# Forget gates, the fourth pair and the unused block number in the second kind of layer

**Profile.** The page is one execution under the profiler, slowest core; times in us unless marked ns, Lnnn a source line. Parts: engine busy times, 40 slices in busy tenths (PEclk is TensorE's granted clock), DMA queues, the critical chain, the costliest instruction groups (busy, mean ns, idle before and its releaser), DMA issues.

```text
span 1494.3 us, 21705 instructions
## 1 busy us (share of the span) xinstructions
PE 1446.4 (97%) x7095; PEld 1203.2 (81%) x7095; DVE 942.6 (63%) x1120; ACT 783.3 (52%) x1012; POOL 105.1 (7%) x111
## 2 busy tenths in 40 slices
PE   5999999999999999999999999999999999999997
PEld 4787888888778888887888888888778888888885
DVE  5565655445755655445678878764456788787544
ACT  5574644345664444445666546544366765465442
POOL 0213000001212000000220000000002200000000
PEclk9999999999999999999999999999999999999998
DMA  7543555464433655555344566555553545666541
GB/s 278 194 140 115 172 194 193 144 205 163 154 128 111 228 190 175 169 198 179 114 164 148 190 225 197 179 192 192 172 180 113 177 151 175 224 197 196 190 149 43
DMA packets 174070, 257.74 MB, mean 172 GB/s; under 512 B 8765, under 2 KB 91919, under 8 KB 173839
## 3 DMA queue, kind: packets, MB, share of 16 engines
q1 hardware_dynamic: 170432, 249.95, 50.6%
q10 hardware_dynamic: 3535, 6.51, 1.4%
HBM read 255.39 MB, written 1.05 MB: 172 GB/s over the span
## 4 chain that ended last, share of the span: by engine, by line
PE 53%; issue 40%; POOL 3%; DVE 2%; ACT 1%; DMA 1%; ACTq 0%; DVEq 0%; POOLq 0%
PE bank L492 13%; PE bank L494 13%; PE bank L493 13%; PE bank L954 4%; PE bank L526 3%; POOL stat L2118 2%; PE bank L953 2%; PE bank L649 1%; PE bank L632 1%; PE bank L606 1%; DMA crows<-in_conv_rows 1%; PE bank L509 1%; PE bank L510 1%; PE bank L511 0%; PE bank L623 0%
## 5 line engine op out<-in xcount | busy, mean ns | idle before, releaser
L1512 DVE TENSOR_TENSOR w_lo<-w_raw,w_hi 128x2048 fp32r<-128x2048 f32 (+1 forms) x251 | 547.6, 2187 | 221.3 <-ACT w_hi L1019 218.5
L1019 ACT CAST w_hi<-w_raw 128x2048 fp32r<-128x2048 f32 (+1 forms) x251 | 455.9, 1825 | 226.1 <-PE bank L494 204.4
L492 PE MATMUL bank<-w_hi,hT 128*128 128x512 f32 (+1 forms) x1056 | 419.1, 397 | 7.7 <-DVE w_lo L1512 6.1
L494 PE MATMUL bank<-w_hi,hT 128*128 128x512 f32 (+1 forms) x1056 | 411.8, 390 | 0.0
L493 PE MATMUL bank<-w_lo,hT 128*128 128x512 f32 (+1 forms) x1056 | 411.1, 389 | 0.0
L492 PEld LDWEIGHTS bank<-w_hi,hT 128*128 128x128 f32 x1056 | 199.0, 188 | 48.4 <-DVE w_lo L1512 6.5
L494 PEld LDWEIGHTS bank<-w_hi,hT 128*128 128x128 f32 x1056 | 198.8, 188 | 41.5
L493 PEld LDWEIGHTS bank<-w_lo,hT 128*128 128x128 f32 x1056 | 199.2, 189 | 38.1
L954 PE MATMUL bank<-hT,w_hi 128*128 128x512 f32 x512 | 178.2, 396 | 0.4 <-DVE sum L2061 0.4
L2118 POOL TENSOR_TENSOR stat<-stat,cst 128x2 f32<-128x2 f32 (+3 forms) x23 | 56.9, 2475 | 1155.6 <-DVE stat L1561 1015.3
L953 PE MATMUL bank<-hT,w_lo 128*128 128x256 f32 x448 | 125.2, 279 | 0.0
(11 more groups left out here) (261 smaller groups left out, 1637.5 us busy)
## 6 DMA issues: line engine op xcount, KB each, us to landing
w_raw<-in_w_gate SPq DMA_DIRECT2D x108, 512.0 KB, 3.9
w_raw<-in_w_up SPq DMA_DIRECT2D x108, 512.0 KB, 4.5
w_raw<-in_w_down SPq DMA_DIRECT2D x104, 512.0 KB, 4.4
w_raw<-in_w_in SPq DMA_DIRECT2D x88, 512.0 KB, 4.3
w_raw<-in_w_out SPq DMA_DIRECT2D x16, 512.0 KB, 4.1
w_raw<-in_w_branch SPq DMA_DIRECT2D x32, 256.0 KB, 3.0
w_raw<-in_w_o SPq DMA_DIRECT2D x16, 512.0 KB, 4.6
bgate<-in_b_gate ACTq DMA_DIRECT2D x16, 256.0 KB, 3.3
```

The lines of the kernel that those rows point to most:

```text
L492: pe.matmul(o, hi[:, kt, rows_of(r)], w_hi[:, s, j, 0:cols], start=begin, stop=False)
L494: mm = pe.matmul(o, lo[:, kt, rows_of(r)], w_hi[:, s, j, 0:cols], start=False, stop=end)
L1019: act.copy(w_hi[:, s, 0:kts, :], w_raw[:, s, 0:kts, :]).then_inc(hi_ready, 1)
L1512: dve.tensor_tensor(w_lo[:, s, 0:kts, :], w_raw[:, s, 0:kts, :], w_hi[:, s, 0:kts, :].bitcast(F32), ALU.subtract).then_inc(lo_ready, 1)
```

**Starting point.**

| | us |
|---|---|
| median of 3 runs | 1498.7 (1497.16 to 1499.43) |
| profiled execution | 1496.12, span 1494.3 |
| TensorE matmuls busy | 1446.4 (97%) |
| VectorE busy | 942.6 (63%) |
| ScalarE busy | 783.3 (52%) |
| GpSimd busy | 105.1 (7%) |

**Reference program.**

```python
h = rms_norm_2(x, g_mix)
(a_q, a_k, a_v, b_qlat, b_kvlat, b_krope,
 c_q, c_k, c_v, c_f, d_val, d_gate) = jnp.split(h @ w_in, split_points, axis=-1)
out_a = chunk_band_attention(heads(a_q, 4), heads(a_k, 4), heads(a_v, 4), rel_bias)
q = (rms_norm_2(b_qlat, g_q_lat) @ w_uq)        # latent product U0
kv = (rms_norm_2(b_kvlat, g_kv_lat) @ w_ukv)    # latent product U1
...
log_f = jax.nn.log_sigmoid(c_f + b_forget)      # the forget gates
f_cum = jnp.cumsum(log_f, axis=1)
out_c = block_causal_attention(heads(c_q, 4), heads(c_k, 4), heads(c_v, 4), 1, f_cum)
...
gates = jax.nn.sigmoid(h @ w_gate + b_gate).reshape(b, s, 4, D_MODEL)   # G0 to G7
x = x + jnp.sum(gates * proj, axis=2) @ w_o                             # proj: B0 to B7
hf = rms_norm_2(x, g_ffn)
x = x + jnp.square(jax.nn.relu(hf @ w_up)) @ w_down
```

**Modification.** Three things are changed in the second kind of layer. The subtraction that ends the forget gates (`lf`) is done by VectorE at the end of step 10 and no longer in the piece of step 11. The turn of the fourth pair (`turn_head(3)`) and its copy by ScalarE move from the piece after U0 to the piece after U1. The block number left out is now the one between U0 and U1 and no longer the last of the layer: U0's eviction counts for two, and U1 opens on the same pair of banks as U0.

```diff
--- before.py
+++ after.py
@@ -459,7 +459,7 @@
                 sp.wait_ge(lo_ready, q.next("slab"))
                 sp.sem_inc(slab_in[s], 32)
 
-            sp.wait_ge(acc_free, 2 + DEPTH * BLOCKS1 + DEPTH * BLOCKS2 - 2)
+            sp.wait_ge(acc_free, 2 + DEPTH * BLOCKS1 + DEPTH * BLOCKS2 - 1)
             sp.dma_start(gfin[:, :], bcast(t["g_final_2"], 0, D)).then_inc(x_in, 16)
             sp.wait_ge(out_ready, 1)
             sp.dma_start(out.rearrange("b (r p) d -> p (b r) d", p=P), outrow[:, :, :]).then_inc(out_done, 16)
@@ -882,8 +882,8 @@
                     pe.wait_ge(pool_ready, q.next("pool"))
                     pe.wait_ge(dve_ready, q.next("dve"))
                     turn_head(2)
+                    yield
                     turn_head(3)
-                    yield
                     yield from heads(4, 12)
                     turn_branch(2)
                     yield
@@ -924,6 +924,8 @@
                     elif name[0] == "U":
                         pe.wait_ge(turn_free, group["latents"] + 2)
                         product(open_block(), lat_hi, lat_lo, ((0, 1), (2,))[n], (384, 512)[n], True, True)
+                        if n == 0:
+                            q.next("blk")
                     else:
                         pe.wait_ge(turn_free, group["branch", n // 2] + 2)
                         at = OUT_OF[n // 2]
@@ -986,7 +988,6 @@
                         slab_product(a, hid2T_hi, hid2T_lo, range(4 * n, 4 * n + 4), NB, n == 0, n == 7)
                         if b == 1 and n == 1:
                             turn_added(skip=1)
-                q.next("blk")
 
 
         @block.scalar
@@ -1297,14 +1298,15 @@
 
                     act.wait_ge(turn_free, q.now("turn") + 1)
 
-                def take_block(dst, cols, scales, n):
+                def take_block(dst, cols, scales, n, blocks=1):
 
                     used(n)
                     a = block_of()
                     act.wait_ge(acc_free, q.now("blk") + 1)
                     for r in range(R):
                         ins = act.activation(dst(r), a[r][:, 0:cols], ACT.Copy, scale=scales[r])
-                    ins.then_inc(acc_free, 1)
+                    ins.then_inc(acc_free, blocks)
+                    q.next("blk", blocks - 1)
 
                 def load_gate_bias(u):
                     act.dma_start(bgate[:, u % 2, :], bcast(
@@ -1419,7 +1421,7 @@
                     if n == 0:
                         act.wait_ge(rstd_ready, q.next("rstd"))
                     dst = (lambda r: qB[:, r].rearrange("p h d -> p (h d)"), lambda r: kvB[:, r, :])[n]
-                    take_block(dst, (384, 512)[n], lat[n], 1)
+                    take_block(dst, (384, 512)[n], lat[n], 1, 2 - n)
 
                 def gate(u):
                     used(2)
@@ -1923,8 +1924,6 @@
                     q.next("turn", 2)
                     yield
                     yield from heads(0, 4)
-                    dve.wait_ge(act_done, done + 2)
-                    dve.tensor_tensor(lf, z, a8, ALU.subtract).then_inc(dve_ready, 1)
                     normalise(0)
 
                     b = next_turn()
@@ -1937,8 +1936,9 @@
                     dve.tensor_copy(cqa[:, :, :, HD + 1], one).then_inc(dve_ready, 1)
                     yield
                     lo_of(obT_lo[0][:, :, :], obT_hi[0][:, :, :])
-                    q.next("turn", 2)
-                    yield
+                    q.next("turn")
+                    yield
+                    q.next("turn")
                     yield from heads(4, 12)
                     lo_of(obT_lo[1][:, :, :], obT_hi[1][:, :, :])
                     yield
@@ -1999,6 +1999,7 @@
                     if n == 0:
                         root()
                     others(1)
+                    q.next("blk", 1 - n)
 
                 def gate(u):
                     used(2)
@@ -2050,6 +2051,9 @@
                     if s >= TAPS_FROM:
                         for _ in range(TAPS_EACH):
                             next(convolution, None)
+                    if s == 10:
+                        dve.wait_ge(act_done, done + 2)
+                        dve.tensor_tensor(lf, z, a8, ALU.subtract).then_inc(dve_ready, 1)
                 assert next(attention, None) is None and next(convolution, None) is None
                 take_x1(l * 16 + 40)
 
@@ -2069,14 +2073,14 @@
                     dve.tensor_tensor(hid2T_lo[:, bass.ds(at, 2), :], sum2[j % 2][:, :, :],
                                       hid2T_hi[:, bass.ds(at, 2), :].bitcast(F32), ALU.subtract).then_inc(hid_lo, 1)
 
-                def add_down(b, signals=1):
+                def add_down(b):
 
                     a = block_of()
                     for r in range(R):
                         ins = dve.scalar_tensor_tensor(x[:, r, b * NB:(b + 1) * NB], a[r][:, :],
                                                        stat[:, S_X2 + r:S_X2 + r + 1],
                                                        x[:, r, b * NB:(b + 1) * NB], ALU.mult, ALU.add)
-                    ins.then_inc(acc_free, signals)
+                    ins.then_inc(acc_free, 1)
 
                 splits(1)
                 hold(dve)
@@ -2096,8 +2100,7 @@
                 take_model((2, 3), l * 16 + 48, skip=1)
                 splits(6)
                 used(8)
-                add_down(1, 2)
-                q.next("blk")
+                add_down(1)
 
             mean_x()
             root()
@@ -2174,7 +2177,7 @@
                 for r in range(R):
                     a, b = p_c[:, r, P:P + 16], p_c[:, r, P + 16:P + 32]
                     rotate(r, a, b, a, b, False)
-                pool.wait_ge(acc_free, q.next("blk", 3) + 2)
+                pool.wait_ge(acc_free, q.next("blk", 4) + 2)
                 for r in range(R):
                     a, b = qB[:, r, :, 64:80], qB[:, r, :, 80:96]
                     rotate(r, a, b, a, b, True)
@@ -2185,7 +2188,7 @@
                 ins.then_inc(pool_ready, 1)
                 root(stat[:, S_VR:S_VR + 2], stat[:, S_VR:S_VR + 2], 2)
                 root_x()
-                q.next("blk", BLOCKS2 - 8)
+                q.next("blk", BLOCKS2 - 9)
             root_x()
 
 
```

**Estimate beforehand.** TensorE was taken to set the pace: 8.0 us of removed waits, less 3.8 us of new waits, plus 1.7 us from full clock, gave 5.9 us less, 1492.8 us, range 1490.2 to 1495.8.

**Outcome.** Run time stayed within half a per cent, down by 0.37%.

The kernel with the change took 1492.09 us, the median of 5 executions (1489.99 to 1493.55), against 1498.22 us for the kernel before (5 executions). The ratio is 0.9963, with a 95% interval of 0.9951 to 0.9975: 6.1 us less, in an interval of some 3.7 to 7.3 us.

The account below looks back on a forecast made before the run.

Parts of the forecast that it names:

- the two waits of 1.75 us for the forget gates: Second kind of layer: TensorE's two waits for the forget gates' subtraction, 3.5 us together, vanish because its inputs are ready long before.
- the new wait of U1 for U0's eviction: With U0 and U1 sharing a bank, U1 waits about 1.9 us in each layer for ScalarE's eviction, costing 3.8 us.
- the fourth pair (2.9 us counted, 2.3 us measured): Its turn moves behind U1, whose product covers TensorE's two waits for the first branch's low part, 2.9 us together.
- The border's term: Between the two layers: renumbering frees the next layer's first bank, so the 1.6 us wait for the down product's eviction goes.
- The step that full clock at U0 would give 1.7 us in one layer: First layer: without the gap ahead, U0 runs at full clock instead of 0.57, saving 1.7 us once.
- That TensorE sets the pace: Where the change acts, TensorE bounds the kernel, busy nearly the whole span; three places with touched waits total 8.0 us.
- the gain lasts to the end: VectorE and ScalarE have idle time behind this stretch, so nearly all of the 5.9 us should last to the end.

**Why the prediction was right in its sum, and where its steps missed.**

The forecast was 5.9 us less, 1492.8 us, and the kernel took 1492.09 us, 6.1 us less than the kernel before. The sum was nearly right, and several of its terms were not: their errors cancelled, which is luck.

The main cause of the measured outcome is that TensorE's standing time behind G0 (the product of the first gate) is now partly filled with U1's product (the second of the two latent products). The fourth pair of heads can be turned only when VectorE has read the low part of the first branch out of the bank, and that comes at the end of a chain on VectorE: eviction of G0, branch, low part of a slab (2.28 us), three taps of the convolution (1.27 us), low part of the branch. With the pair's turn moved behind U1, and nothing else changed, the stretch from the start of G0's last matmul to that of G1's first fell at full clock from 10.40 to 9.26 us, and the kernel took 1495.53 us against 1498.79 us. With the whole change but the turn put back behind U0, the stretch was 10.04 us in place of 8.90 us, and the kernel took 1496.26 us. Both ways this part is worth 1.14 us in each layer, 2.3 us in two. The traces show 3.84 us at full clock for the whole change: 1.50 us in each of two layers and 0.84 us at the border between them. That the low part of the slab and the taps are what makes the chain long is read from the timeline, where VectorE has no gap; no run changed VectorE's order there.

The step that the two waits of 1.75 us for the forget gates "should go whole" was right of the waits and wrong of the time. With the gates alone moved the waits went, the wait before the fourth pair grew from 1.47 to 3.15 us, and the stretch shrank by 0.37 us only: 0.7 us in two layers where 3.5 us had been counted, and the kernel took 1498.88 us against 1497.74 us, no measurable gain. Those 0.37 us are nearly what VectorE's chain gained: from start to start 0.07 us between G0's eviction and the next instruction, where the subtraction stood, and 0.27 us behind the branch, where VectorE had waited for TensorE's cumulative sum.

The step that charged 3.8 us for the new wait of U1 for U0's eviction read the wait to the tenth (1.87 us per layer were measured, 1.9 us forecast) and was wrong of its price. With U0 and U1 on banks of their own again, that wait went away, another of 1.8 us appeared before the fourth pair, and the stretch stayed at 8.90 us. So in waits 8.0 - 3.8 = 4.2 us were forecast where the traces show 3.84 us. That is the luck: the gain was counted too high by 2.8 us for the gates, by 0.6 us for the fourth pair (2.9 us counted, 2.3 us measured) and by 0.8 us for the border, and the cost of the shared banks too high by 3.8 us.

The border's term was mis-sized. The wait of 1.6 us for the down product's eviction went, but TensorE started the next layer only 0.84 us sooner; 0.74 us of idle time remains there (0.62 us in a second profile of the same kernel), for which the profile names no releaser. The next round of the layers' loop begins at that point; whether its instructions take the time was not tried.

The step that full clock at U0 would give 1.7 us in one layer saw a real effect, of 1.54 us in the stretch (11.94 against 10.40 us), and gave it a cause that its own rows did not bear out: the same wait of 1.75 us stood ahead of U0 in both layers, and the clock behind it was 0.57 in one and 1.00 in the other. U0 does run at 1.00 after the change, but in the profiled execution U1, behind the 1.87 us wait, ran at 0.55, and the first layer's stretch was 10.42 us where 8.90 us is the full-clock figure. The Trainium skill, in "TensorE: Matmul & The Clock Gate", section "A second HAM failure mode: psum-queue depth-cycling", describes a kernel in which short idle times of TensorE between groups of matmuls made its clock go back and forth between the two levels. These traces agree so far that half clock came behind waits of 1.75 and 1.87 us in one layer and not in the other of the same execution.

What remains between 3.84 us in the traces and 5.6 to 6.7 us in the medians goes with the clock. The mean granted clock of the whole change was 0.9948 and 0.9947 in two sets of executions (5 and 6), that of the kernel before 0.9934 and 0.9926 (35 and 17), and every kernel with only a part of the change lay at 0.9924 to 0.9935. Over all 118 of these executions, with a level for each set of executions and one slope for all, a span is 0.9 us longer for each 0.001 that the clock is lower (an estimate by least squares). By that slope the difference of 0.0014 to 0.0021 is worth 1.2 to 1.9 us, and at the same clock the whole change is 4.2 us faster than the kernel before, near the 3.84 us. So the 1.7 us that the forecast counted for the clock had about the right size, by luck too. Why the full change keeps the clock up more often than its parts is open. Half-clock stretches also lie where nothing was changed: near 445 us and behind 1483 us in all eight profiles, and between 120 and 130 us in seven, not in that of the kernel before.

That TensorE sets the pace and that the gain lasts to the end was right: nothing that was saved in these stretches was given back later. From G1 of the second layer to the end it took 330.8 us after the change and 330.9 us before.

**What to carry to other kernels.**

Before adding up the waits of the pacing engine, ask of each what its releaser would have been waiting for if the wait before it had gone: two waits that hang on one chain on another engine have one price, the end of that chain. Here the removal of 3.5 us of waits gave 0.7 us, and 3.8 us of new waits cost nothing. Work that the pacing engine can do without the chain (here U1's product) should be moved in front of the instruction that needs it; a wait for a shared bank that ends before such a chain does was free here (8.90 us with and without it). The two profiles of the changed kernel differ by 1.5 us in span, 1491.7 against 1490.2 us, through one stretch at half clock (10.42 against 8.90 us), so compare stretches at the same clock and not only spans.

**What the runs showed of the hardware.**

The granted clock fell to half in or behind waits of only 1.5 to 3.2 us in a stream of matmuls that was otherwise dense, in some executions and some layers and not in others. In the eight profiled executions of this study, 8 of the 16 passes through the stretch had part of it at half clock. Where the same kernel has a pass at full clock beside it, the loss was 0.8 to 1.6 us: 11.94 against 10.40 us where U0 had a mean clock of 0.57, 10.42 against 8.90 us where U1 had 0.55, and least, 9.70 against 8.90 us, with U0 and U1 on banks of their own. In the profiles of the whole change it was 1 of 4 passes, in the others 7 of 12, too few to say that the change is the reason. Near 445 us all eight profiles have half clock behind a wait of 1.50 us at 443 us. The time of one and the same kernel followed its mean clock: in 35 executions the kernel before took spans of 1492.3 to 1494.1 us at 0.996 and of 1497.2 to 1498.0 us at 0.991.
